# A ring of weight buffers of six slots in place of seven, with several operations reordered, in a two-layer hybrid backbone step

### What is the reference?

```python
for l in range(DEPTH):                      # DEPTH = 2
    mc = ada_mod(c_ctx[None], mod_w[l], mod_b[l])    # 6 x 1024 columns: shift, scale, gate, twice
    ms = ada_mod(c, mod_w[l], mod_b[l])
    hc = modulate(rms_norm(xc, norm1_g[l]), mc[0], mc[1])
    hs = modulate(rms_norm(xs, norm1_g[l]), ms[0], ms[1])
    oc, os_ = even_mixer(...) if l % 2 == 0 else odd_mixer(...)   # h @ w_in, mix, @ w_out
    xc = xc + mc[2] * oc
    xs = xs + ms[2] * os_
    hc = modulate(rms_norm(xc, norm2_g[l]), mc[3], mc[4])
    hs = modulate(rms_norm(xs, norm2_g[l]), ms[3], ms[4])
    xc = xc + mc[5] * hier_moe(hc, ...)      # 32 experts: 1024x256 gate, 1024x256 up, 256x1024 down
    xs = xs + ms[5] * hier_moe(hs, ...)
# inside even_mixer, per direction: logf = log(lb + (1 - lb) * sigmoid(z)), its running sums, a chunked scan
```

### What was edited?

The ring has six slots in place of seven. The cached keys and values of attention get a buffer of their own and are loaded at the start, where they shared the buffer of the gains and were loaded later. The gain of the second norm is loaded without waiting for the end of attention. After chunk QA, VectorE makes the running sums before it adds the bias to the modulation block, not after it. In the mixture of experts `room` (the count of tokens that overflow) and `who` (the list for SyncE) change places on VectorE. The scratch space for GpSimd's DMA descriptors takes its default size instead of 2048.

```diff
@@ -36,7 +36,7 @@
 TILES = [2, 2, 4, 4, 2, 4, 4, 2, 4, 4]
 NT = len(TILES)
 ROUNDS = -(-(S * P - QCAP) // CAP)
-RING = 7
+RING = 6
 SLOT = 4096
 MB = 6
 BIG = 1.0e30
@@ -183,7 +183,7 @@
         DEC = small[:, 8:24].rearrange("p (h n) -> p h n", h=HA)
         GNA = gain[:, 0:512]
         QNG = sb("QNG", [P, 2, P])
-        CKV = gain[:, 512:1024].rearrange("p (a n) -> p a n", a=2)
+        CKV = sb("CKV", [P, 2, 2 * P])
         ssA, rsA = small[:, 24:32], small[:, 32:40]
 
         AT_ = [scratch[:, a:a + n * P].rearrange("p (a c) -> p a c", c=P)
@@ -355,8 +355,8 @@
         expert_exp = sem("expert_exp")
         mask_ready = sem("mask_ready")
         prefix_done = sem("prefix_done")
+        count_ready = sem("count_ready")
         who_ready = sem("who_ready")
-        count_ready = sem("count_ready")
         sel_ready = sem("sel_ready")
         wsel_ready = sem("wsel_ready")
         gather0_done = sem("gather0_done")
@@ -533,6 +533,8 @@
             router_weights(0)
             pool.dma_start(QNG[:, 0, :], A["attn_qn_g"][0].partition_broadcast(P)).then_inc(late_params_in, 16)
             pool.dma_start(QNG[:, 1, :], A["attn_kn_g"][0].partition_broadcast(P)).then_inc(late_params_in, 16)
+            pool.dma_start(CKV[:, 0, :], A["cache_attn_k"][0, 0].rearrange("t h d -> t (h d)")).then_inc(late_params_in, 16)
+            pool.dma_start(CKV[:, 1, :], A["cache_attn_v"][0, 0].rearrange("t h d -> t (h d)")).then_inc(late_params_in, 16)
             for l in range(2):
                 pool.dma_start(rbias[:, l, 0:NG], A["moe_b_group"][l:l + 1]).then_inc(late_params_in, 16)
                 pool.dma_start(rbias[:, l, NG:], A["moe_b_expert"][l:l + 1]).then_inc(late_params_in, 16)
@@ -548,8 +550,6 @@
             pool.wait_ge(gain_used, 1)
             pool.dma_start(GNA, A["hgrn_norm_g"][0].rearrange("h v -> (h v)").partition_broadcast(P))\
                 .then_inc(late_params_in, 16)
-            pool.dma_start(CKV[:, 0, :], A["cache_attn_k"][0, 0].rearrange("t h d -> t (h d)")).then_inc(late_params_in, 16)
-            pool.dma_start(CKV[:, 1, :], A["cache_attn_v"][0, 0].rearrange("t h d -> t (h d)")).then_inc(late_params_in, 16)
             for d in range(2):
                 pool.dma_start(S0A[:, d, :].rearrange("p (h v) -> p h v", h=HA),
                                A["state_hgrn"][0, 0, d].rearrange("h k v -> k h v")).then_inc(late_params_in, 16)
@@ -558,14 +558,14 @@
                 pool.wait_ge(states_ready, d + 1)
                 pool.dma_start(O["new_state_hgrn"][0, 0, d].rearrange("h k v -> k h v"),
                                ST[:, 3, :].rearrange("p (h v) -> p h v", h=HA)).then_inc(state_out, 16)
+            pool.wait_ge(gs_ready, 1)
+            next_gain(1, A["norm2_g"][0])
+
             pool.wait_ge(attn_qk_ready, 1)
             pool.dma_start(O["new_attn_k"][0, 0].rearrange("t h d -> t (h d)"),
                            QKV[:, 0, 4:6, :].rearrange("p a b -> p (a b)")).then_inc(out_sem, 16)
             pool.dma_start(O["new_attn_v"][0, 0].rearrange("t h d -> t (h d)"),
                            QKV[:, 0, 6:8, :].rearrange("p a b -> p (a b)")).then_inc(out_sem, 16)
-            pool.wait_ge(gs_ready, 1)
-            pool.wait_ge(attn_out_done, 2)
-            next_gain(1, A["norm2_g"][0])
             pool.wait_ge(out_sem, 32)
             next_gain(2, A["norm1_g"][1])
             pool.wait_ge(logit_done, 1)
@@ -1626,14 +1626,13 @@
                     dve.wait_ge(f_ready, 3)
                     V.scalar_tensor_tensor(out=QT[:, :, :], in0=byhead, scalar=float(P) ** -0.5, in1=SG[:, :, :],
                                            op0=ALU.mult, op1=ALU.mult).then_inc(in_free_v, 1)
+                    sums()
+                    centred(0)
+                    to_edge(0)
                 else:
                     V.tensor_copy(IV[:, 1, :], PS[:, bank + 1, :]).then_inc(in_free_v, 1)
                 if i in MOD_BANK:
                     late_mod(MOD_BANK[i])
-                if c == QA:
-                    sums()
-                    centred(0)
-                    to_edge(0)
 
             def second_half(c):
 
@@ -1943,11 +1942,11 @@
 
                 select(0)
                 ranks()
-                who()
+                room()
                 dve.wait_ge(gather1_done, NT * l + 1)
                 xg_half(1, 0).then_inc(xg1_ready, 1)
                 select(1)
-                room()
+                who()
                 tile(0)
                 if l == 0:
 
@@ -2154,7 +2153,7 @@
     import concourse.bacc as bacc
     from concourse.bass_utils import run_bass_kernel_spmd as run
 
-    nc = bacc.Bacc("TRN2", target_bir_lowering=False, num_devices=1, dynamic_dma_scratch_size=2048)
+    nc = bacc.Bacc("TRN2", target_bir_lowering=False, num_devices=1)
     arrays, ins, outs = {}, {}, {}
     for name in _INS:
         a = np.ascontiguousarray(inputs[name])
```

### What did one profiled run look like?

The page is one execution under the profiler, slowest core; times in us unless marked ns, Lnnn a source line. Parts: engine busy times, 40 slices in busy tenths (PEclk is TensorE's granted clock), DMA queues, the critical chain, the costliest instruction groups (busy, mean ns, idle before and its releaser), DMA issues.

```text
span 1100.9 us, 13296 instructions
## 1 busy us (share of the span) xinstructions
PE 959.7 (87%) x5597; PEld 514.6 (47%) x5597; DVE 300.6 (27%) x656; ACT 193.7 (18%) x350; POOL 24.8 (2%) x45
## 2 busy tenths in 40 slices
PE   3899999798999977967799999999997999868863
PEld 0475445544665544533344444444444665445431
DVE  1323347704531211100414122231016312111103
ACT  1111114402210100000220222443012110000001
POOL 2000000000000000000000011000000000000000
PEclk9999999998999998987899999999997999989987
DMA  9999969970399999999954343047420799999992
GB/s 292 398 394 403 340 263 396 414 306 12 113 363 418 418 418 415 420 416 400 389 190 153 133 177 147 2 172 285 149 99 1 300 365 415 417 418 415 416 417 85
DMA packets 77793, 323.27 MB, mean 294 GB/s; under 512 B 4892, under 2 KB 4948, under 8 KB 61092
## 3 DMA queue, kind: packets, MB, share of 16 engines
q1 hardware_dynamic: 74756, 312.78, 72.0%
q0 software_dynamic: 2976, 9.61, 2.4%
HBM read 316.34 MB, written 6.03 MB: 293 GB/s over the span
## 4 chain that ended last, share of the span: by engine, by line
PE 61%; DMA 22%; SPq 8%; DVE 5%; ACT 2%; issue 2%; DVEq 0%
PE PS L593 59%; DMA ring<-in_moe_w_down 15%; SPq L500 7%; DMA ring<-in_moe_w_gate 5%; DMA ring<-in_mod_w 2%; DVE H L1497 1%; DVE scratch L1487 1%; PE PS L639 1%; SPq L467 0%; ACT L1174 0%; DVE scratch L1522 0%; DVE X L1524 0%; ACT scratch L1172 0%; PE PS L1112 0%; SPq L486 0%
## 5 line engine op out<-in xcount | busy, mean ns | idle before, releaser
L593 PE MATMUL PS<-ring,scratch 128*32 128x256 f32 (+4 forms) x2720 | 309.1, 469 | 71.4 <-DMA ring<-in_moe_w_gate 34.2
L593 PE MATMUL PS<-ring,HT 128*128 128x512 f32 x576 | 254.1, 598 | 3.8 <-issue 2.7
L593 PEld LDWEIGHTS PS<-ring,scratch 128*32 128x32 f32 (+2 forms) x2720 | 149.6, 129 | 228.5 <-issue 191.8
L593 PEld LDWEIGHTS PS<-ring,HT 128*128 128x128 f32 x576 | 109.0, 192 | 137.4 <-issue 135.3
L593 PE MATMUL PS<-scratch 128*128 128x512 f32 (+2 forms) x440 | 117.0, 437 | 4.4 <-issue 1.5
L1935 DVE TENSOR_TENSOR scratch<-PS,scratch 128x256 f32<-128x256 f32 x20 | 8.5, 425 | 283.9 <-ACT scratch L1328 283.9
L593 PEld LDWEIGHTS PS<-scratch 128*128 128x128 f32 (+1 forms) x440 | 56.1, 193 | 59.8 <-issue 55.6
L593 PE MATMUL PS<-scratch,H 128*128 128x128 f32 x640 | 81.1, 282 | 0.0
L593 PEld LDWEIGHTS PS<-scratch,H 128*128 128x128 f32 x640 | 75.9, 195 | 9.2 <-issue 9.2
L593 PE MATMUL PS<-ring,cpad 128*32 128x512 f32 x384 | 47.5, 632 | 13.0 <-DMA ring<-in_mod_w 12.9
L1328 ACT ACTIVATE scratch<-PS 128x256 f32<-128x256 f32 x20 | 7.7, 383 | 263.1 <-PE PS L593 263.1
(11 more groups left out here) (273 smaller groups left out, 616.4 us busy)
## 6 DMA issues: line engine op xcount, KB each, us to landing
ring<-in_moe_w_gate SPq DMA_DIRECT2D x56, 1024.0 KB, 18.6
ring<-in_moe_w_up SPq DMA_DIRECT2D x56, 1024.0 KB, 21.8
ring<-in_moe_w_down SPq DMA_DIRECT2D x56, 1024.0 KB, 22.9
ring<-in_mod_w SPq DMA_DIRECT2D x24, 2048.0 KB, 13.8
ring<-in_odd_w_in SPq DMA_DIRECT2D x12, 2048.0 KB, 19.7
ring<-in_even_w_in SPq DMA_DIRECT2D x7, 2048.0 KB, 21.1
ring<-in_moe_w_gate SPq DMA_DIRECT2D x4, 2048.0 KB, 15.9
ring<-in_moe_w_up SPq DMA_DIRECT2D x4, 2048.0 KB, 18.1
```

What stands on the lines that cost most here:

```text
L593: return nc.tensor.matmul(out, lhsT, rhs, start=start, stop=stop, skip_group_check=True, **kw)
```

### How long did it take before?

| what | value |
|---|---|
| median of 3 runs | 1102.26 us (1101.58 to 1103.07) |
| the profiled execution's own time | 1103.07 us |
| its span in the profile | 1100.9 us |
| TensorE busy | 959.7 us, 87% of the span |
| VectorE busy | 300.6 us, 27% |
| ScalarE busy | 193.7 us, 18% |
| DMA | 323.27 MB, mean 294 GB/s |
| chain that ended last | PE 61%, DMA 22%, SyncE's DMA issue (SPq) 8%, DVE 5% |

### What did the forecast say?

TensorE through the even projection and the weight stream through both mixtures of experts set the end; 9 + 1.5 + 10 + 0.6, about 21 us slower, gives 1123.5 us, 8 times in 10 between 1117 and 1130.

### Faster or slower?

The kernel now needs 2.7% more time.

| | median of the runs | lowest to highest |
|---|---|---|
| before | 1102.59 us | 1101.58 to 1103.07 us |
| after | 1132.48 us | 1129.96 to 1133.27 us |

The ratio after to before is 1.0268, with a 95% interval of 1.025 to 1.0286: about 30 us slower. The forecast was slower by 21 us, so the direction was right and the time lies 2.5 us above the stated range. The profiled execution after took 1131.86 us, its span is 1129.7 us, 28.8 us over the span before.

What follows compares the result with a forecast made beforehand.

Steps and rivals of the forecast that it cites:

- TensorE waits for the bias behind the sums: Even projection, ahead of chunk IA: bias addition ends near 108.4 us, so IA starts about 9 us later, nothing regained.
- low clock after that wait: Even projection, after the wait for the bias: idle TensorE may restart at the lower clock, 1 to 2 us.
- experts, one item of 2 MB per layer: Both mixtures of experts: each slot-freeing issue is one item earlier in the order, 2.1 MB at 417 GB/s, twice 5.0 us.
- early load of the cached keys and values: Loaded first slice at the start: 0.26 MB more to load adds about 0.6 us.
- the later list of ranked experts costs nothing: Experts: no added cost, since with six slots the list's first load waits for the first tile's slot anyway.
- The failed step: Even projection: TensorE alone sets the pace there; the weight stream counted only in the experts, no term for the missing slot.

### Why was the prediction right in direction and too small?

The main cause of the 30 us is two edits of about equal weight. Moving the running sums ahead of the bias addition costs 14.7 us: with that edit alone undone the changed kernel took 1117.74 us in place of 1132.48, and with that edit alone made in the kernel before, the time went from 1102.12 to 1117.91 us. Taking one slot from the ring costs 15.2 us: with that alone, 1117.32 us. The forecast had about 10.5 us for the first of them and 10 for the second. The traces place most of both. With and without the moved sums the changed kernel differs by 9.0 us of TensorE's wait for the bias, 2.3 us of chunk IA at the lower clock, 1.9 us in two chunks ahead of it and 1.6 us at the lower clock behind a later wait. With six slots alone 1.3 us are lost ahead of the experts and 4.8 and 5.8 us in them, 11.8 in all in an execution 2.4 us faster than the median. The other edits (early load of the cached keys and values and of the gain, `room` before `who`, the descriptor scratch) can't be told from nothing by time: the changed kernel with the sums put back, which has them and six slots, stands 0.4 us above six slots alone, whose own runs spread over 3.7 us.

Point by point, with the terms as the two profiles show them (the span grew by 28.8 us):

| step of the prediction | forecast | measured |
|---|---|---|
| TensorE waits for the bias behind the sums | 9 us | 9.0 us (wait 9.78 against 0.81) |
| low clock after that wait | 1 to 2 us | 2.3 us (chunk IA 16.26 against 14.00) |
| experts, one item of 2 MB per layer | 5.0 + 5.0 us | 4.2 + 5.0 us |
| early load of the cached keys and values | 0.6 us | can't be told: the first chunk starts 0.4 us later (50.03 against 49.59), but 0.8 us later (50.38) in a kernel without that load |
| waits for the last modulation weights, and the low clock there | none | 5.1 us (3.5 and 1.6) |
| chunks ZF and ZB | none | 1.9 us |
| from layer 0's last expert tile to layer 1's first | none | 1.0 us |

**The wait behind the sums** was read rightly, cause and size. TensorE needed the bias addition because chunk IA overwrites the PSUM bank that the block lies in. When the block was put into another bank, with the sums still first, TensorE went on without a gap and the kernel took 1117.31 us, the same as with the sums put back.

**The clock** after that wait was sized too small. After the 9.78 us of idling, the granted clock over chunk IA is 0.87 (111 to 127 us), where it was 1.00 before. In the views by stretch (busy time of each engine with its instructions, granted clock, DMA share, GB/s), the kernel after and then the one with ten dummy matmuls in the wait:

```profile
111.00:127.00 16.00, 16.00 (x36) 6.68 (x39) 0.00 (x0) 0.00 (x0) 0.00 (x0) 0.87 0.25 100
```

```profile
110.60:124.50 13.90, 13.90 (x32) 5.99 (x32) 0.00 (x0) 0.00 (x0) 0.00 (x0) 1.00 0.31 122
```

With the wait filled by dummy matmuls IA ran in 14.00 us and the kernel took 1129.20 us, 3.3 us less. The Trainium skill, in "TensorE: Matmul & The Clock Gate", section "What's actually happening", says that the array's clock is throttled by default to 1.2 GHz and that activity releases it to 2.4 GHz; this trace agrees, with the same chunk at 16.26 us behind idling and 14.00 us behind dummies.

**The experts** were sized rightly: one item per layer. The slot that came free at 327.98 us held the next item's gate weights before and the item ahead of them after (346.60, with TensorE 18.6 us later), the full rate stayed at 414 to 419 GB/s, and one item at that rate is 5.0 us. The prediction also held that the later list of ranked experts costs nothing, because the first ranked load waits for the first tile's slot anyway. No cost shows, but the reason was wrong. The load waits for the list: it was issued at 316.58 us, 2.69 us behind the list (313.89), as it was 2.68 us behind it before. With six slots alone, where the list came sooner, it was issued 3.9 us after the first tile began (293.63 to 297.50); here it is 5.6 us (310.96 to 316.58). These 1.7 us cost nothing later: the slot at 346.60 came free no later on TensorE's clock, and the experts lost 4.2 and 5.0 us here, against 4.8 and 5.8 with six slots alone.

**The failed step** is that the even projection was taken to be bound by TensorE alone, so that the missing slot was put at nothing there, without a reason. No wait for weights showed there before. But the stream ran at 410 GB/s through the last 26 us of it (181 to 207 us), and the last modulation weights landed at 199.6 us (issued at 183.54, 16.1 us to landing), about 4 us ahead of the matmuls that read them (the second half of the block that starts at 202.08), less than the 5.0 us of one item. With six slots TensorE waits for them: 1.30 us with the ring as the only edit, 3.12 us with all edits but the order of the sums, 3.53 us (0.23 + 0.20 + 3.10) with all. In the kernel after, the matmuls behind the last wait also ran at the lower clock, sixteen records in 3.52 us where they take 1.92 at full clock:

```profile
221.00:224.40 3.40, 3.40 (x17) 0.54 (x17) 0.04 (x1) 0.00 (x0) 0.00 (x0) 0.52 1.02 407
```

The granted clock is 0.52 there, next to the lower level. Waits and clock together make the 5.1 us. The clock's 1.6 us can't be laid to the wait alone: with the modulation block in another bank TensorE waited the same 3.10 us there, and with the sums put back 3.12, and both did the sixteen records in 1.92 us. Why the clock fell in the one and not in the others stays open. The growth of the wait from 1.30 to 3.12 us fits the gain's 0.5 MB, which the change loads in the middle of this stretch: at 410 GB/s that is 1.3 us, an estimate. With the sums put back the gain, issued at 183.40 us, landed 8.5 us later, while a ring load issued before it, at 179.64, took 18.0 us: the gain overtook it. The Trainium skill, in "DMA: Bandwidth & Descriptors", section "Queues, rings and completion order", says that each DMA engine goes round robin over the queues that have work; this trace agrees, by that overtaking. The load of the gain was not undone alone, so its share of the wait is argued, not shown.

**Open** is 1.9 us in the chunks ZF and ZB, which come before any edit of the order acts. Before, with six slots alone, and with the sums put back, they took 27.86 us; in all five profiles in which the sums came first they took 29.4 to 29.9 us, at a granted clock of 0.93 to 0.95. The loss is the lower level at their start. From 49 to 52 us, the kernel after and then the one with six slots alone:

```profile
49.00:52.00 3.00, 2.17 (x6) 1.63 (x6) 0.69 (x1) 1.88 (x2) 0.52 (x1) 0.50 1.05 413
```

```profile
49.00:52.00 3.00, 2.98 (x14) 2.66 (x15) 0.00 (x0) 1.13 (x1) 0.70 (x1) 1.00 1.03 407
```

TensorE's waits just ahead are the same in both (1.98, 0.69 and 0.83 us; 1.99, 0.68 and 0.83). The engines' work up to there is the same but for the early loads, and the kernel with the sums moved alone, which has no such loads, shows it too. The kernel with the other bank has it (29.71 us) and still took 1117.31 us. One profile of each kernel doesn't settle whether this comes with the order of the sums or by chance.

Open too is the 1.0 us from layer 0's last expert tile to layer 1's first. The same 32 matmuls of 128 columns ahead of layer 1's first tile took 5.28 us before, 5.24 with six slots alone and 5.26 with the sums moved alone, but 6.67 to 6.71 us in all five kernels that have the other edits. In the kernel after the granted clock was 0.59 there (868.7 to 881.3 us), where it was 0.69 before (846.5 to 857.5). So the 1.0 us goes with the other edits; why the clock was lower there is not shown.

### What carries over to other kernels?

An operation that is hidden where it stands may become the whole of a wait when it is put ahead of one that releases another engine: look at who waits for the instruction that is being pushed back, and for which PSUM bank. If the order must change, the bank can be changed as well. A slot taken from a prefetch ring cost here about one item's transfer time (4.2 to 5.8 us, where one item at the full rate takes 5.0) in each stretch where the stream is first held by full slots and then sets the pace. That TensorE shows no wait for weights in a stretch where the stream runs at its full rate doesn't mean that a slot can go: look at how far ahead of their use the last weights land, here 4 us.

### What did the runs show of the hardware?

A wait of TensorE can be paid twice, but short ones were not each time. The 9.78 us wait was followed by 2.3 us lost at the lower clock, in both kernels whose TensorE idled through it (chunk IA 16.26 and 16.31 us). Behind waits of 2.44 and 3.10 us for the last modulation weights the sixteen records took 3.42 and 3.52 us, but behind waits of 2.74, 3.10 and 3.12 us in other kernels 1.92, at full clock: the length of the wait alone didn't decide it. A float32 matmul of 512 columns takes 0.87 us at full clock and shows as two records in these views (17.43 us and x40 for 20 of them), so counting records halves its price.
